# Second scans of the last channel group placed inside attention, K and V of the first heads copied by VectorE

### Which function is being tuned?

```python
h = h + hybrid_mixer(rms_norm(h, ln_mix_g), ...)
h = h + conv_glu_ffn(rms_norm(h, ln_ffn_g), ...)
return rms_norm(h, final_norm_g)

# in hybrid_mixer: proj = xn @ w_in, split in lru_x, lru_g, q_lat, kv_lat, k_rope
h_sum = rg_lru(xc, ..., reverse=False) + rg_lru(xc, ..., reverse=True)
# rg_lru: r, i = sigmoid(gates); a = exp(-8 r softplus(-lam))
#         u = sqrt(1 - a*a) * (i * xc);  h_t = a_t * h_(t-1) + u_t  (a scan over the sequence)
y_lru = gelu(lru_g) * h_sum
q = einsum('bsr,rhd->bshd', rms_norm(q_lat, q_norm_g), w_uq)      # 8 heads, 64 + 32 (rope)
kv = einsum('bsr,rhd->bshd', rms_norm(kv_lat, kv_norm_g), w_ukv)  # k_nope 64, v 64
y_mla = dense_attention_blocked(q_full, k_full, v)                # softmax over 2048 keys
y = concat(rms_norm(y_lru, g_lru), rms_norm(y_mla, g_mla))
out = y @ w_o
```

### What does the change do?

Order of VectorE at the end of the LRU: the second pass of channel group 3 (two multiplications and two scans), its sum and its output leave their place ahead of V and go behind `pv_scale(0)` and `pv_scale(1)`, that is into attention's groups 8 to 25. VectorE then also scales the first part of Q of block 3 (`q_nope_last`) and copies all of K, units 0 to 3 too; ScalarE copies no K. V blocks 0 to 9 are made and copied before attention's first score, 10 to 15 between groups 0 and 4. K of later heads is made later (groups 8 to 15 and 31 to 40 in place of 5 to 28), Q of blocks 4 to 8 at groups 42 to 59 in place of 31 to 56. V, K of heads 4 to 7, Q, the residual tiles and some small tiles get other addresses; Q gets a third buffer. w_o is loaded in three parts. The memset of VA's ones and the first part of w_o no longer wait for the last scan. Later Q matmuls are split over two groups each. The wait for the stored residual moves from VectorE's first product of the feed-forward part to GpSimd's first load of w_down.

The diff, cut to its core:

```diff
-    QT = [sb(f"QT{i}", R + 106496 + 8192 * i, BF16, [8, 512]) for i in range(2)]
-    KT = [sb(f"KT{i}", R + (16384, 40960)[i], BF16, [4, T]) for i in range(2)]
-    VA = sb("VA", R + 122880, BF16, [NB * 8, 66])
+    QTC = [sb(f"QT{i}", R + (144896, 114688, 106496)[i], BF16, [8, 512]) for i in range(3)]
+    QT = [QTC[0], QTC[1], QTC[2], QTC[1]]
+    KT = [sb(f"KT{i}", R + (16384, 40448)[i], BF16, [4, T]) for i in range(2)]
+    VA = sb("VA", R + 56832, BF16, [NB * 8, 66])
-    h1t = [sb(f"h1t{i}", R + 57344 + 4096 * i, F32, [D]) for i in range(4)]
+    h1t = [sb(f"h1t{i}", R + 122880 + 4096 * i, F32, [D]) for i in range(4)]
...
-    K_AT = {5: 4, 6: 5, 9: 6, 10: 7, 11: 8, 12: 9, 20: 10, 21: 11, 23: 12, 24: 13, 27: 14, 28: 15}
-    Q_AT = {31: 4, 36: 5, 41: 6, 46: 7, 56: 8}
-    STAT_AT = 50
+    K_AT = {8: 4, 9: 5, 11: 6, 12: 7, 14: 8, 15: 9, 31: 10, 33: 11, 35: 12, 36: 13, 39: 14, 40: 15}
+    Q_AT = {42: 4, 45: 5, 48: 6, 51: 7, 59: 8}
+    STAT_AT = 53
...
             def v_mm(s, v):
-                if v == 0:
-                    e.wait_ge(*SCN.at(s, 3, 1, 1))
-                if v >= 2:
+                if v < 2:
+                    e.wait_ge(*QND.at(s, 3, v))
+                elif v in (10, 11):
+                    e.wait_ge(*KEV.at(s, v - 8))
+                else:
                     e.wait_ge(*VAD.at(s, v - 2))
-                else:
-                    e.wait_ge(*QNP.at(s, 3, v))
...
-                if it in (2, 4, 6) and kbs[0] % 4 == 0:
+                if it in (0, 2, 4, 6) and kbs[0] % 4 == 0:
                     e.wait_ge(*KEV.at(s, it * 2 + kbs[0] // 4))
...
 TensorE:
+                for v in range(4):
+                    v_mm(s, v)
                 k_mm(s, 0)
                 q_transpose(s, 0)
                 k_mm(s, 1)
                 q_transpose(s, 1)
-                k_mm(s, 2)
-                e.wait_ge(*QNP.at(s, 3, 1))
-                fill(4, 7)
-                k_mm(s, 3)
-                q_transpose(s, 2)
-                fill(2, 7)
-                q_transpose(s, 3)
-                for v in range(NB):
-                    v_mm(s, v)
...
+                q_transpose(s, 2)
+                q_transpose(s, 3)
+                for v in range(4, 7):
+                    v_mm(s, v)
+                e.wait_ge(*KEV.at(s, 1))
+                for v in range(7, 10):
+                    fill(1, 3)
+                    v_mm(s, v)
+                e.wait_ge(*KPED[0].at(s, 3))
+                e.wait_ge(*QTE.at(s, 3))
+                score(s, 0)
+                score(s, 1)
+                k_mm(s, 2)
+                k_mm(s, 3)
+                attention(s, 0)
+                v_mm(s, 10)
+                attention(s, 1)
+                attention(s, 2)
+                v_mm(s, 11)
...
 ScalarE:
-                for blk in range(4):
+                for blk in range(3):
                     q_nope(s, blk)
                 table_for_exp(s, 4)
-                k_evacuate(s, 0)
-                q_evacuate(s, 0)
-                k_evacuate(s, 1)
-                q_evacuate(s, 1)
-                k_evacuate(s, 2)
-                k_evacuate(s, 3)
-                q_evacuate(s, 2)
-                q_evacuate(s, 3)
+                for blk in range(4):
+                    q_evacuate(s, blk)
...
 VectorE:
-                    if c == 3:
-                        for blk in range(4):
-                            q_rope(s, blk)
-                    lru_scan(s, c, 1, 0)
-                    lru_scan(s, c, 1, 1)
                     if c + 1 < 4:
+                        lru_scan(s, c, 1, 0)
+                        lru_scan(s, c, 1, 1)
...
-                for v in range(NB):
+                q_rope(s, 3)
+                q_nope_last(s)
+                for blk in range(3):
+                    q_rope(s, blk)
+                for v in range(4):
+                    v_evacuate(s, v)
+                later_k_evacuate(s, 0)
+                later_k_evacuate(s, 1)
+                for v in range(4, 10):
+                    v_evacuate(s, v)
+                later_k_evacuate(s, 2)
+                later_k_evacuate(s, 3)
+                for v in range(10, NB):
                     v_evacuate(s, v)
                 later_k_evacuate(s, 4)
                 later_k_evacuate(s, 5)
                 pv_scale(s, 0)
+                lru_scan(s, 3, 1, 0)
                 later_k_evacuate(s, 6)
                 later_k_evacuate(s, 7)
+                pv_scale(s, 1)
+                lru_scan(s, 3, 1, 1)
                 lru_sum(s, 3)
                 lru_out(s, 3)
-                pv_scale(s, 1)
-                later_k_evacuate(s, 8)
...
 GpSimd:
-                e.wait_ge(*SCN.at(s, 3, 1, 1))
+                e.wait_ge(*FG.at(s, 3, 3))
+                e.wait_ge(*IUX.at(s, 2, 1, 1))
                 e.memset(VA[:, :, 64:65], 1.0).then_inc(*VONE.tick(s))
                 load_w_o(s, 0)
```

More of the change, by code:

```diff
@@ L146, in emit_program @@
     hd = [sb(f"hd{i}", R + (145408, 173056)[i], F32, [T]) for i in range(2)]
-    hl = [sb(f"hl{i}", R + 40960 + 8192 * i, F32, [T]) for i in range(2)]
-    QT = [sb(f"QT{i}", R + 106496 + 8192 * i, BF16, [8, 512]) for i in range(2)]
-    KT = [sb(f"KT{i}", R + (16384, 40960)[i], BF16, [4, T]) for i in range(2)]
-    VA = sb("VA", R + 122880, BF16, [NB * 8, 66])
-    QST_AT = (36352, 65536, 69120, 72704)
+    hl = [sb(f"hl{i}", R + 40448 + 8192 * i, F32, [T]) for i in range(2)]
+    QTC = [sb(f"QT{i}", R + (144896, 114688, 106496)[i], BF16, [8, 512]) for i in range(3)]
+    QT = [QTC[0], QTC[1], QTC[2], QTC[1]]
+    KT = [sb(f"KT{i}", R + (16384, 40448)[i], BF16, [4, T]) for i in range(2)]
+    VA = sb("VA", R + 56832, BF16, [NB * 8, 66])
+    QST_AT = (36352, 73728, 85504, 153088)
     qst = [sb(f"qst{i}", R + QST_AT[i], BF16, [8, 96]) for i in range(4)]
@@ L155, in emit_program @@
     qt2 = [sb(f"qt2{i}", R + QST_AT[i] + 2560, F32, [8, 32]) for i in range(4)]
-    qsl = [sb(f"qsl{i}", R + (36352, 144896)[i], BF16, [8, 128]) for i in range(2)]
+    qsl = [sb(f"qsl{i}", R + (36352, 195584)[i], BF16, [8, 128]) for i in range(2)]
     qu1 = sb("qu1", R + 38400, F32, [8, 32])
     qu2 = sb("qu2", R + 39424, F32, [8, 32])
-    GST = sb("GST", R + 40448, F32, [8, NB])
+    GST = sb("GST", R + 197632, F32, [8, NB])
     PT = [sb(f"PT{i}", R + 181248 + 2048 * i, BF16, [1024]) for i in range(4)]
@@ L287, in emit_program @@
     QNP = sig("q_nope_done")
+    QND = sig("q_nope_by_dve")
     QRP = sig("q_rope_prod")
@@ L294, in emit_program @@
     KMM = sig("k_mm")
-    KEA = sig("kT_by_act")
     KEV = sig("kT_by_dve")
@@ L381, in xcb_of @@
         return xcb_e if s > 0 and c == 0 else xcb[c % 2]
-    K_BANK = (1, 3, 5, 1)
-    NK0 = 4
-    K_AT = {5: 4, 6: 5, 9: 6, 10: 7, 11: 8, 12: 9, 20: 10, 21: 11, 23: 12, 24: 13, 27: 14, 28: 15}
-    Q_AT = {31: 4, 36: 5, 41: 6, 46: 7, 56: 8}
-    STAT_AT = 50
+    K_AT = {8: 4, 9: 5, 11: 6, 12: 7, 14: 8, 15: 9, 31: 10, 33: 11, 35: 12, 36: 13, 39: 14, 40: 15}
+    Q_AT = {42: 4, 45: 5, 48: 6, 51: 7, 59: 8}
+    STAT_AT = 53
     LASTD = 11
@@ L406, in first_block, with k_bank @@
         return it // 8 * 4 if it < 24 else 12 + (it - 24) // 8 * 2
+    def k_bank(u):
+        return (1, 3)[u] if u < 2 else 6 + u % 2
     def kt(h):
@@ L452, in transpose_q @@
                 e.wait_ge(*QPAD.at(s))
-                if blk % 4 == 0 and blk >= 8:
-                    e.wait_ge(*SMM.at(s, 64 * (blk // 4 - 1) - 1))
-                e.dma_start_transpose(out=QT[blk // 4 % 2][:, :, (blk % 4) * 128:(blk % 4 + 1) * 128],
+                if blk == 12:
+                    e.wait_ge(*SMM.at(s, 127))
+                e.dma_start_transpose(out=QT[blk // 4][:, :, (blk % 4) * 128:(blk % 4 + 1) * 128],
                                       in_=qsl[blk % 2][:, :, :].rearrange("p h d -> p (h d)")).then_inc(*QTD[blk % 4].tick(s, blk))
@@ L693, in q_transpose @@
             def q_transpose(s, blk):
[L694 to L697, removed]
+                e.wait_ge(*QNP.at(s, min(blk, 2), 1))
+                if blk == 3:
+                    e.wait_ge(*QND.at(s, 3, 1))
                 e.wait_ge(*QPE.at(s, blk, 1))
                 for h in range(8):
-                    i = e.transpose(bank16((0, 2, 4, 0)[blk])[0:96, h * 128:(h + 1) * 128], qst[blk][:, h, :], IDENT[:, :])
+                    i = e.transpose(bank16((0, 2, 4, 5)[blk])[0:96, h * 128:(h + 1) * 128], qst[blk][:, h, :], IDENT[:, :])
                 i.then_inc(*QTP.tick(s, blk))
@@ L705, in k_mm @@
                     e.wait_ge(*SCN.at(s, 3, 0, 1))
-                if u < 3:
+                if u < 2:
                     e.wait_ge(*QNP.at(s, u, 1))
[L708 to L715, removed]
+                elif u < 4:
+                    e.wait_ge(*VAD.at(s, u + 6))
+                elif u < 6:
+                    e.wait_ge(*VAD.at(s, u + 10))
                 else:
@@ L718, in later_k_mm, with later_q_mm @@
                 hp, t = u // 4, u % 4
```

(96 more changed lines are left out.)

### What does the profiler show before the change?

How to read it: one execution, slowest core, us unless ns; L and a number is a source line. 1 busy time by engine, 2 the same in 40 slices (tenths; PEclk the granted TensorE clock), 3 DMA queues, 4 the chain that set the end, 5 groups by cost and what they waited for, 6 DMA issues and landing times.

```text
span 1891.2 us, 34094 instructions; the slowest of 8 cores (1883.3 to 1891.2 us)
## 1 busy us (share of the span) xinstructions
PE 1718.7 (91%) x11884; PEld 869.5 (46%) x11884; DVE 1267.9 (67%) x1493; ACT 1221.0 (65%) x1377; POOL 358.0 (19%) x634
## 2 busy tenths in 40 slices
PE   4676599999999999999997667999999999999998
PEld 2322255557644444444553224555674444444443
DVE  3869973445588989844546998444457988897322
ACT  4599999999744454423536999999995444543111
POOL 3600141221211111112340004212121111110000
PEclk9878799999999999999999788999999999999999
DMA  9300051444746455437452001434474454542332
GB/s 239 58 1 0 23 117 31 110 110 115 150 51 63 55 56 63 51 88 227 149 114 69 0 23 38 101 82 106 106 155 79 52 66 51 65 53 51 130 107 98
DMA packets 201205, 156.09 MB, mean 83 GB/s; under 512 B 163792, under 2 KB 170704, under 8 KB 201040
## 3 DMA queue, kind: packets, MB, share of 16 engines
q0 software_dynamic: 109728, 47.07, 21.4%
q1 hardware_dynamic: 91312, 106.84, 20.1%
HBM read 149.02 MB, written 33.55 MB: 97 GB/s over the span
## 4 chain that ended last, share of the span: by engine, by line
PE 55%; ACT 20%; DVE 10%; issue 10%; DMA 3%; POOL 1%; ACTq 0%; DVEq 0%; SPq 0%; POOLq 0%
PE ps L875 19%; PE ps L891 14%; ACT PT L1165 11%; PE ps L779 7%; DVE acc L1544 4%; DVE acc L1540 4%; PE ps L755 4%; PE ps L828 3%; PE ps L639 2%; PE ps L627 2%; PE ps L596 1%; PE ps L662 1%; ACT acc L1197 1%; DMA w_in_f<-w_in 1%; ACT ra L1119 1%
## 5 line engine op out<-in xcount | busy, mean ns | idle before, releaser
L875 PE MATMUL ps<-hnT,wupb 128*128 128x512 bf16 x2816 | 608.8, 379 | 0.0
L1165 ACT ACTIVATE PT<-ps 128x1024 bf16<-128x1024 f32 x512 | 496.2, 1022 | 16.9 <-PE ps L779 9.8
L875 PEld LDWEIGHTS ps<-hnT,wupb 128*128 128x128 bf16 x2816 | 275.3, 98 | 330.8
L1197 ACT ACTIVATE acc<-ps,CST 128x1024 f32<-128x1024 f32 x176 | 208.6, 1199 | 192.6 <-PE ps L875 191.8
L779 PE MATMUL ps<-QT,KT 96*128 96x512 bf16 (+1 forms) x1280 | 304.7, 335 | 15.4 <-ACT PT L1165 10.3
L1540 DVE SCALAR_TENSOR_TENSOR acc<-ps,CST,acc 128x1023 f32<-128x1023 f32 (+1 forms) x176 | 225.2, 1280 | 48.7 <-ACT acc L1197 44.1
L1544 DVE SCALAR_TENSOR_TENSOR acc<-ps,CST,acc 128x1023 f32<-128x1023 f32 (+1 forms) x176 | 225.8, 1283 | 18.7 <-DVE acc L1540 0.5
L828 PEld LDWEIGHTS ps<-VA,PT 128*128 128x128 bf16 x4096 | 191.8, 97 | 95.7 <-issue 2.4
L828 PE MATMUL ps<-VA,PT 128*128 128x65 bf16 x4096 | 207.3, 193 | 0.4 <-ACT PT L1165 0.4
L1242 ACT ACTIVATE ysq<-yo 128x1024 bf16<-128x1024 f32 x32 | 33.8, 1056 | 207.2 <-DVE yo L1564 207.2
L1934 POOL DMA_DIRECT2D wupb<-w_up x88 | 78.1, 894 | 461.3 <-PE ps L875 413.0
(11 more groups left out here) (188 smaller groups left out, 2055.6 us busy)
## 6 DMA issues: line engine op xcount, KB each, us to landing
wupb<-w_up POOLq DMA_DIRECT2D x88, 256.0 KB, 6.7
xt<-x SPq DMA_DIRECT2D x32, 512.0 KB, 7.3
h1t<-x SPq DMA_DIRECT2D x32, 512.0 KB, 4.6
out<-h1t SPq DMA_DIRECT2D x32, 512.0 KB, 2.7
hr<-out SPq DMA_DIRECT2D x32, 512.0 KB, 4.7
out<-yo SPq DMA_DIRECT2D x32, 512.0 KB, 3.0
wdbA<-w_down POOLq DMA_DIRECT2D x22, 256.0 KB, 7.6
wdbB<-w_down POOLq DMA_DIRECT2D x18, 256.0 KB, 7.6
```

The costliest lines, as they stand in the source:

```text
L875: i = e.matmul(bank(part * 4 + t), wupb[j % 2][:, k, part * 128:(part + 1) * 128], hnT[:, t, k, :], start=k == 0, stop=k == 7)
L1165: e.activation(out=PT[g % 4][:, :].rearrange("p (a b) -> p a b", a=2), in_=PS[:, 2 * (g % 2):2 * (g % 2) + 2, :], func=AF.Exp).then_inc(*E ...
L1197: i = e.activation(out=acc[part][:, hf * HT:(hf + 1) * HT].rearrange("p (a b) -> p a b", a=2), in_=PS[:, part * 4 + hf * 2:part * 4 + hf * ...
```

### How fast was the old version?

| what | before |
|---|---|
| time, median of 3 | 1893.27 us |
| time of the profiled execution | 1892.81 us |
| span of its slowest core | 1891.2 us (all: 1883.3 to 1891.2) |
| PE busy | 1718.7 us, 91% |
| VectorE (DVE) busy | 1267.9 us, 67% |
| ScalarE (ACT) busy | 1221.0 us, 65% |
| first exp of attention, sequence 0 and 1 | 239.90 us and 1157.57 us after the span's start |
| exp of attention, 512 of 128x1024 | 496.2 us, 1022 ns each |

### Faster or slower?

The edit cost 0.59% of the run time.

The kernel got slower: the ratio of its time to the time before is 1.0059, 95% interval 1.0043 to 1.0076, which is 11 us of 1893. Its runs took 1903.20, 1903.63 and 1906.40 us.

What follows compares the result with a forecast made beforehand. It took ScalarE, then exp and later TensorE, to bound the kernel: 5.2 us off ScalarE, less 0 to 2 us of held-up scores, likeliest 4.2 us per sequence, 8.4 us for two, gives 1885 us, range 1880 to 1892.

Steps and rivals of the forecast that it cites:

- ScalarE loses 5.2 us of work and the first exp comes about 5 us earlier: Between LRU and first exp: K copies (4.6 us) and a quarter of Q scaling (0.6 us) leave ScalarE, in each sequence.
- V 10 to 15, or K of heads 4 and 5 with the rotary rows behind the last scan's output, hold scores up by 0 to 2 us: Early attention: 7.1 us of scans and K units 2 and 3 join a busy VectorE, delaying scores 0 to 2 us.
- VectorE has slack from group 32 on, and the later K and Q were moved there: Attention from group 32: VectorE had slack for the later K and Q; no cost was given for them.
- The whole rest shifts with the first exp, as ScalarE and then TensorE are full: After the first exp: everything shifts with its start, about 5 us earlier; net gain 3 to 5 us per sequence.
- The strongest other way: VectorE falls behind by 8 us, 1899 us: Attention: some 13 us of work meets 5 us of gaps, heads 4 and 5 come late; slower by over 0.2%: 0.11.

### Why was the prediction wrong?

It forecast 1885 us, 8 us faster; the kernel came out 11 us slower.

**The main cause.** The change puts the last two loads of w_o (256 KB each) 0.2 us ahead of the first transposing transfer of a later Q block, and it brings the later Q blocks closer together (3 groups in place of 5). The transfer lands 7.4 us after its issue, VectorE wants its source buffer after 2.3 us and waits 5.3 us for it, and exp loses 5.7 us in each of two sequences. With these loads moved ahead of that Q block and nothing else changed, the first two of these transfers landed after 3.3 us (median) and the kernel took 1.0010 times the time before in place of 1.0059: (1.0059 - 1.0010) x 1893 = 9 us of the 11 came back. The closer spacing has its part in it: before the change such a transfer landed as late, 7.2 us after its issue beside four w_o loads, but VectorE wanted the buffer only after 5.3 us, waited 2.04 us, and exp lost nothing. What the old spacing alone would have given back was not measured.

**The second cause** is why that kernel is not faster than before, though its first exp comes 4.4 us earlier. VectorE's chain up to the output of the last channel group (V, K 0 to 7, two multiplications and scans, sum, output) now ends at 266.5 us, where it ended at 258.8:

```profile
256.44 2.35 DVE L1427 SCALAR_TENSOR_TENSOR yTl<-hl,CST,yTl 128x2048 bf16<-128x2048 f32 x1 [0.18 <-DVE hl L1421]
...
264.15 2.35 DVE L1417 SCALAR_TENSOR_TENSOR yTl<-hl,CST,yTl 128x2048 bf16<-128x2048 f32 x1 [0.18 <-DVE hl L1411]
```

The sum and this output were not moved from ahead of V, as the description of the change has it: before the change, too, they stood behind K 7, inside attention (253.98 and 256.44 us). What was put ahead of them there are the two multiplications and scans. The rotary rows of K of heads 4 to 7 wait for the output, and with them the exp of group 32. In the changed kernel the debt shows earlier, at K unit 8, whose matmul waits 3.12 us for a copy queued behind the scan, and costs 5.0 us with the slower matmuls after it. With K 8 and 9 made four groups later that wait was gone and 4.9 us stood before the exp of group 32 instead, at no gain (1.0077). With K 8 and 9 later, the w_o loads moved and the first moved scan put into VectorE's gap of 3.03 us, the output ended 3.3 us earlier than without the scan's move, and the kernel took 0.9973 times the time before.

Between the forecast and the measured time lie 19 us. Moving the w_o loads gave back 9 of them; the rest is what the debt of VectorE costs, 5.0 us in each sequence, and the kernel with all three edits got 7 us of that back: (1.0010 - 0.9973) x 1893. So the two causes are nearly equal in size.

Point by point:

- *ScalarE loses 5.2 us of work and the first exp comes about 5 us earlier.* Right: 4.4 us, 235.51 in place of 239.90 us. TensorE held back the rest; ScalarE waited 2.04 us for the first score in place of 0.99.
- *V 10 to 15, or K of heads 4 and 5 with the rotary rows behind the last scan's output, hold scores up by 0 to 2 us.* This is a step that failed, by size. The place was named rightly; the price was 5.0 us. The sum of VectorE's work up to that output was not laid against the time at which the exp of group 32 wants it. The prediction had the numbers: VectorE 9.02 of 10 us busy and 7.1 us of scans more.
- *VectorE has slack from group 32 on, and the later K and Q were moved there.* This step failed too, and with it the prediction missed the main cause: it put the price of the later Q at nothing, and it was 5.7 us in each sequence. VectorE has the slack: in the second wait it is 3.17 of 10 us busy. But Q there runs through two source buffers that a transfer has to empty, so its pace is that of the transfer. The new place of the w_o loads was passed over, and so was what the closer spacing leaves for the transfer.
- *The whole rest shifts with the first exp, as ScalarE and then TensorE are full.* Right in itself: what the first 64 exps won or lost reached the end. The feed-forward part of the first sequence starts 6.3 us later, which is 5.0 + 5.7 - 4.4; in the kernel with all three edits the stretch up to the 64th exp was 0.4 and 4.0 us shorter than before in the two sequences, and the time was 5 us less.
- *The strongest other way: VectorE falls behind by 8 us, 1899 us.* The right mechanism for the second cause, but the debt made 5 us in each sequence, not 8: it undid the gain of 4.4 us (with the w_o loads moved and the debt left the kernel took 1.0010 times the time before) and is not what made the kernel slower.

### What carries over to other kernels?

When work moves behind a barrier of the schedule, add up the receiving engine's queue to the next result that another engine waits for, and compare the two times; its mean load says nothing of that date, and a wait removed at one consumer may stand in full at the next. A load that has time enough can still cost its issue slot: look at which small transfer that an engine waits for starts just behind it, and how much slack that engine has left, as the same late landing (7.2 us) had cost exp nothing before the change. An earlier start is worth its full length only after the last deadline in the stretch has moved with it.

### What was not expected of the hardware?

- A small transposing transfer of another engine's queue landed 7.4 us after its issue with two loads of 256 KB issued 0.2 us ahead of it, and after 3.3 us with the same loads issued 4.8 us ahead. Before the change one landed after 7.2 us with four such loads issued from 5.8 us ahead on, so the distance alone does not tell: those four took up to 8.7 us to land.
- A standstill of TensorE of 3.1 to 3.2 us cost more than itself: after it the granted clock was 0.50, the lower level (1.2 of 2.4 GHz), in 255 to 260 us and in 296 to 302 us; the pair of score matmuls took 1.06 us in place of 0.59, and 1.2 to 1.6 us of exp's time went in the groups behind each wait.
